# A transformer trunk on eight cores: the own block kept in reversed order through layer one

**Profile.** The page is one execution under the profiler, slowest core; times in us unless marked ns, Lnnn a source line. Parts: engine busy times, 40 slices in busy tenths (PEclk is TensorE's granted clock), DMA queues, the critical chain, the costliest instruction groups (busy, mean ns, idle before and its releaser), DMA issues.

```text
span 491.9 us, 6635 instructions; the slowest of 8 cores (484.2 to 491.9 us)
## 1 busy us (share of the span) xinstructions
PE 477.9 (97%) x2480; PEld 402.2 (82%) x2480; DVE 335.4 (68%) x540; ACT 300.5 (61%) x472; POOL 56.2 (11%) x39
## 2 busy tenths in 40 slices
PE   6999999999999999999999999999999899999995
PEld 5887899888898888888888888888787587678984
DVE  1595899838645665678345464688646997787895
ACT  3693778634353445654437584867528967658773
POOL 0000000063920000097600000000000000000000
PEclk8899999999999999999999999999999999999999
DMA  6971255000310005000345554636529668546481
GB/s 194 272 231 42 70 180 173 9 0 1 128 45 1 0 1 171 2 0 1 108 174 201 187 186 131 256 129 208 176 68 319 199 231 277 192 146 197 151 317 46
DMA packets 21362, 66.64 MB, mean 135 GB/s; under 512 B 4051, under 2 KB 4435, under 8 KB 20947
## 3 DMA queue, kind: packets, MB, share of 16 engines
q1 hardware_dynamic: 21187, 66.22, 41.0%
q10 hardware_dynamic: 144, 0.01, 0.0%
HBM read 65.69 MB, written 0.52 MB: 135 GB/s over the span
## 4 chain that ended last, share of the span: by engine, by line
PE 90%; DMA 5%; DVE 2%; ACT 1%; issue 1%; DVEq 0%; SPq 0%; ACTq 0%
PE Z L440 15%; PE Z L442 15%; PE Z L441 15%; PE S L418 4%; PE Z L461 3%; PE Z L463 3%; PE Z L462 3%; PE S L597 3%; DMA w_raw<-in_mem_kv 3%; PE S L617 2%; DMA w_raw<-in_a_in 2%; PE Z L564 2%; PE Z L563 2%; PE Z L562 2%; PE S L761 1%; PE S L777 1%
## 5 line engine op out<-in xcount | busy, mean ns | idle before, releaser
L1376 DVE TENSOR_TENSOR w_lo<-w_raw,w_hi 128x1024 fp32r<-128x1024 f32 x107 | 127.9, 1230 | 40.1 <-ACT w_hi L898 39.8
L898 ACT ACTIVATE w_hi<-w_raw 128x1024 fp32r<-128x1024 f32 x107 | 108.8, 1055 | 23.1 <-DMA w_raw<-in_mem_kv 9.1
L440 PE MATMUL Z<-w_hi,XS 128*128 128x512 f32 x192 | 78.4, 408 | 0.0
L442 PE MATMUL Z<-w_hi,XS 128*128 128x512 f32 x192 | 75.0, 391 | 0.0
L441 PE MATMUL Z<-w_lo,XS 128*128 128x512 f32 x192 | 74.9, 390 | 0.0
L1999 POOL TENSOR_TENSOR E<-E,T 128x512 f32<-128x512 f32 x14 | 23.9, 1705 | 183.8 <-ACT E L1017 183.3
L442 PEld LDWEIGHTS Z<-w_hi,XS 128*128 128x128 f32 x192 | 36.0, 188 | 7.7
L441 PEld LDWEIGHTS Z<-w_lo,XS 128*128 128x128 f32 x192 | 36.2, 188 | 6.5 <-issue 0.2
L440 PEld LDWEIGHTS Z<-w_hi,XS 128*128 128x128 f32 x192 | 36.2, 188 | 6.5 <-issue 0.2
L440 PE MATMUL Z<-w_hi,MHI 128*128 128x512 f32 x64 | 28.0, 437 | 2.7 <-DVE w_lo L1376 2.7
L1503 DVE TENSOR_TENSOR E<-CW 128x512 f32<-128x512 f32 x28 | 26.8, 999 | 0.0
(11 more groups left out here) (303 smaller groups left out, 1067.5 us busy)
## 6 DMA issues: line engine op xcount, KB each, us to landing
w_raw<-in_a_in SPq DMA_DIRECT2D x39, 512.0 KB, 3.6
w_raw<-in_b_in SPq DMA_DIRECT2D x24, 512.0 KB, 4.3
w_raw<-in_mem_kv SPq DMA_DIRECT2D x16, 512.0 KB, 4.2
w_raw<-in_a_out SPq DMA_DIRECT2D x12, 512.0 KB, 3.3
w_raw<-in_b_out SPq DMA_DIRECT2D x12, 512.0 KB, 5.7
x_raw<-in_x SPq DMA_DIRECT2D x7, 512.0 KB, 14.6
w_raw<-in_kv SPq DMA_DIRECT2D x4, 512.0 KB, 5.1
MT<-in_memt SPq DMA_DIRECT2D x1, 1024.0 KB, 4.6
```

The lines of the kernel that those rows point to most:

```text
L440: mm(bank(j), hi(k), wh, start=(n == 0), stop=False)
L442: ins = mm(bank(j), lo(k), wh, start=False, stop=end)
L898: A(w_hi[slot(u)][:, :, :], w_raw[slot(u)][:, :, :], ACT.Copy).then_inc(s_w_hi, 1)
L1376: TT(w_lo[slot(u)][:, :, :], w_raw[slot(u)][:, :, :], w_hi[slot(u)][:, :, :].bitcast(F32), ALU.subtract)\
```

**Timings so far.**

- time, median of 3 executions (lowest to highest): 491.29 us (490.53 to 508.37)
- the profiled execution: its own time: 493.7 us
- its slowest core's span, from first to last instruction: 491.9 us (cores: 484.2 to 491.9)
- TensorE matmuls busy: 477.9 us, 97% of the span
- VectorE busy: 335.4 us, 68%
- ScalarE busy: 300.5 us, 61%
- GpSimd busy: 56.2 us, 11%
- share of TensorE in the chain that ended last: 90% (DMA 5%, VectorE 2%, ScalarE 1%)
- granted clock of TensorE, mean: 0.992 on the slowest core, 0.991 to 1.000 on all

**Task.**

```python
log_f = logaddexp(log(lb), log1p(-lb) + log_sigmoid(f_pre))
k = (1.0 - lb) * sigmoid(-f_pre)
q = silu(q_pre)
# S_t = diag(f_t) S_{t-1} + k_t v_t^T ;  o_t = S_t^T q_t
o = rms_norm(o) * out_norm_g * silu(g_main)
o_mem = memory_attention(mq, mem_n, w_mem_kv[layer]) * silu(g_mem)
y = concatenate([o, o_mem]) @ w_out
h = h + rms_norm(y) * post_norm_g
```

**Patch.** The own block's 128 columns of x are written reversed when x is split, and the sum of squares that gives each token's norm is written reversed for the same columns. Queries, keys, gates, values and outputs of the own block are then all in reversed order in layer one, so the writes and reads that reversed them become plain ones, and the permutation of the values and its copy are gone. `o_turn` transposes the own block's output with `flip` in the identity's place. Splitting one write into parts turns one instruction into two or three in `x_high`, `x_low` and the last sum of squares.

```diff
@@ -33,6 +33,7 @@
 HALF = 512
+OWN = HALF - P
 HEADS = 8
@@ -410,12 +411,12 @@
-            def turn(name, blocks, wait):
+            def turn(name, blocks, wait, back=()):
...
                 for i, b in enumerate(blocks):
-                    ins = nc.tensor.transpose(out[:, i * P:(i + 1) * P], b, ident[:, :])
+                    ins = nc.tensor.transpose(out[:, i * P:(i + 1) * P], b, (flip if i in back else ident)[:, :])
                 ins.then_inc(s_side, 1)
@@ -483,7 +484,7 @@
                 for half in range(2):
-                    mm(begin(("ss", half)), ones[:, :], SQ[:, 1, 0, half * HALF:(half + 1) * HALF], start=True, stop=True)\
+                    mm(begin(("ss", half)), ones[:, :], SQ[:, 0, 0, half * HALF:(half + 1) * HALF], start=True, stop=True)\
                         .then_inc(s_side, 1)
@@ -598,14 +599,6 @@
-            def turned_values(b):
-                def work():
-                    job_taken(pe, JOB[f"v{b}"] + TB - 1)
-                    pe.wait_ge(s_flip, 1)
-                    out = begin(("vr", b))
-                    mm(out, flip[:, :], VW[:, 1, b * HALF:(b + 1) * HALF], start=True, stop=True).then_inc(s_side, 1)
-                return work
-
             def state(b):
@@ -624,8 +617,6 @@
                     side_taken(pe, ("lv", b, LEVELS - 2), ("lv", b, LEVELS - 1), ("st", b))
-                    if w:
-                        side_taken(pe, ("vr", b))
                     pe.wait_ge(s_qc, b + 1)
@@ -643,7 +634,7 @@
                 for i in range(4 * b):
-                    between = ({0: [level(0, 7)], 1: [state(0)], 3: [turned_values(0)], 4: [mix(0, 0)], 6: [mix(0, 1)]}, {},
+                    between = ({0: [level(0, 7)], 1: [state(0)], 4: [mix(0, 0)], 6: [mix(0, 1)]}, {},
                                {2: [kd_turn(4)]}, {3: [kd_turn(5)]})[i]
@@ -707,9 +698,11 @@
                 def work():
+                    pe.wait_ge(s_flip, 1)
                     src = [O[:, w, (2 * i + k) * P:(2 * i + k + 1) * P] if i < 4 else
                            OM[:, w, (2 * (i - 4) + k) * P:(2 * (i - 4) + k + 1) * P] for k in range(2) for w in range(2)]
-                    turn(("oT", i), src, lambda: side_taken(pe, ("mo", 0), ("mo", 1)) if i >= 4 else pe.wait_ge(s_gate, 2 + 2 * (i // 2)))
+                    turn(("oT", i), src, lambda: side_taken(pe, ("mo", 0), ("mo", 1)) if i >= 4 else pe.wait_ge(s_gate, 2 + 2 * (i // 2)),
+                         back=(1, 3))
                 return work
@@ -721,7 +714,7 @@
             xw = window_x(xhi), window_x(xlo)
-            pair("mq", *xw, {0: [turned_values(1)], 1: [mix(1, 0)], 4: [mix(1, 1)]})
+            pair("mq", *xw, {1: [mix(1, 0)], 4: [mix(1, 1)]})
             pair("gm", *xw, {4: [mq_turn(0)], 5: [mq_turn(1)]})
@@ -909,10 +902,12 @@
-            def x_high(k):
+            def x_high(k, first=0):
                 act.wait_ge(s_x_in[k], 16)
-                A(XS[:, :, 0, k, :], x_raw[:, k, :].rearrange("p (a n) -> p a n", a=2), ACT.Copy, scale=pre_col[:, 0, k:k + 1])\
-                    .then_inc(s_xhi, 1)
+                if not first:
+                    A(xhi[0][:, k, :], x_raw[:, k, 0:HALF], ACT.Copy, scale=pre_col[:, 0, k:k + 1])
+                A(xhi[1][:, k, 0:OWN], x_raw[:, k, HALF:HALF + OWN], ACT.Copy, scale=pre_col[:, 0, k:k + 1])
+                A(xhi[1][:, k, OWN:][:, ::-1], x_raw[:, k, HALF + OWN:], ACT.Copy, scale=pre_col[:, 0, k:k + 1]).then_inc(s_xhi, 1)
@@ -924,8 +919,7 @@
             A(w_hi[0][:, 0], w_raw[0][:, 0], ACT.Copy).then_inc(s_w_hi_half, 1)
-            act.wait_ge(s_x_in[0], 16)
-            A(XS[:, 1, 0, 0, :], x_raw[:, 0, HALF:], ACT.Copy, scale=pre_col[:, 0, 0:1]).then_inc(s_xhi, 1)
+            x_high(0, HALF)
             x_high(1)
@@ -1021,10 +1015,6 @@
-            def turned_copy(b):
-                side_full(act, ("vr", b))
-                side_read(A(VW[:, 1, b * HALF:(b + 1) * HALF], side(("vr", b)), ACT.Copy), ("vr", b))
-
             def o_copy(b, w):
@@ -1039,7 +1029,6 @@
                 if b:
-                    turned_copy(0)
                     act.wait_ge(s_q, 4)
@@ -1184,7 +1173,6 @@
-            turned_copy(1)
             o_copy(1, 0)
@@ -1380,10 +1368,13 @@
-            def x_low(k):
+            def x_low(k, first=0):
                 dve.wait_ge(s_xhi, k + 1)
-                STT(XS[:, :, 1, k, :], x_raw[:, k, :].rearrange("p (a n) -> p a n", a=2), pre_col[:, 0, k:k + 1],
-                    XS[:, :, 0, k, :].bitcast(F32), ALU.mult, ALU.subtract).then_inc(s_xlo, 1)
+                for half, a, b in ((0, 0, HALF), (1, 0, OWN))[1 if first else 0:]:
+                    STT(xlo[half][:, k, a:b], x_raw[:, k, half * HALF + a:half * HALF + b], pre_col[:, 0, k:k + 1],
+                        xhi[half][:, k, a:b].bitcast(F32), ALU.mult, ALU.subtract)
+                STT(xlo[1][:, k, OWN:][:, ::-1], x_raw[:, k, HALF + OWN:], pre_col[:, 0, k:k + 1],
+                    xhi[1][:, k, OWN:].bitcast(F32)[:, ::-1], ALU.mult, ALU.subtract).then_inc(s_xlo, 1)
@@ -1397,9 +1388,7 @@
             TT(w_lo[0][:, 0], w_raw[0][:, 0], w_hi[0][:, 0].bitcast(F32), ALU.subtract).then_inc(s_w_lo_half, 1)
-            dve.wait_ge(s_xhi, 1)
-            STT(XS[:, 1, 1, 0, :], x_raw[:, 0, HALF:], pre_col[:, 0, 0:1], XS[:, 1, 0, 0, :].bitcast(F32), ALU.mult, ALU.subtract)\
-                .then_inc(s_xlo, 1)
+            x_low(0, HALF)
             x_low(1)
@@ -1416,7 +1405,8 @@
             dve.wait_ge(s_xacc, 3)
-            TT(SQ[:, 1, 0, :], SQ[:, 1, 0, :], SQ[:, 1, 1, :], ALU.add).then_inc(s_xacc, 1)
+            TT(SQ[:, 0, 0, 0:SEQ - P], SQ[:, 1, 0, 0:SEQ - P], SQ[:, 1, 1, 0:SEQ - P], ALU.add)
+            TT(SQ[:, 0, 0, SEQ - P:][:, ::-1], SQ[:, 1, 0, SEQ - P:], SQ[:, 1, 1, SEQ - P:], ALU.add).then_inc(s_xacc, 1)
             dve.wait_ge(s_first, 16 * 2)
@@ -1437,7 +1427,7 @@
                 TT(T[:, 1, j // 2, 1, h, :], s[:, :, 0, :], bc(R[:, PAST:PAST + P], 2), ALU.mult)
-                ins = TT(T[:, 0, j // 2, 1, h, ::-1], s[:, :, 1, :], bc(R[:, PAST + P:], 2), ALU.mult)
+                ins = TT(T[:, 0, j // 2, 1, h, :], s[:, :, 1, :], bc(R[:, PAST + P:], 2), ALU.mult)
                 job_read(ins, JOB["q"] + j)
@@ -1469,7 +1459,7 @@
                 STT(T[:, 0, h // 4, 0, h % 4, :], FE[h][:, w[0]], oml[:, h:h + 1], FT[h % 2][:, w[0]], ALU.mult, ALU.mult)
-                STT(T[:, 1, h // 4, 0, h % 4, ::-1], FE[h][:, w[1]], oml[:, h:h + 1], FT[h % 2][:, w[1]], ALU.mult, ALU.mult).then_inc(s_fk, 1)
+                STT(T[:, 1, h // 4, 0, h % 4, :], FE[h][:, w[1]], oml[:, h:h + 1], FT[h % 2][:, w[1]], ALU.mult, ALU.mult).then_inc(s_fk, 1)
@@ -1482,7 +1472,7 @@
                                              ALU.mult, ALU.add)
-                nc.vector.tensor_tensor_scan(CW[:, 1, h % 4, ::-1], one.to_broadcast([P, P]), FT[h % 2][:, PAST + P:], 0.0,
+                nc.vector.tensor_tensor_scan(CW[:, 1, h % 4, ::-1], one.to_broadcast([P, P]), FT[h % 2][:, PAST + P:][:, ::-1], 0.0,
                                              ALU.mult, ALU.subtract).then_inc(s_fcum, 1)
@@ -1513,8 +1503,7 @@
                     side_full(dve, ("o", 0, 1))
-                pt = PT[:, :, 1, ::-1] if w else PT[:, :, 0, :]
-                side_read(TT(pt, side(("dg", b, w)).rearrange("p (h t) -> p h t", h=4), bc(ident[:, :], 4), ALU.mult), ("dg", b, w))
+                side_read(TT(PT[:, :, w, :], side(("dg", b, w)).rearrange("p (h t) -> p h t", h=4), bc(ident[:, :], 4), ALU.mult), ("dg", b, w))
@@ -1522,7 +1511,7 @@
                 if half == P:
-                    ins = COPY(PT2[:, :, ::-1], side(name).rearrange("p (h t) -> p h t", h=4))
+                    ins = COPY(PT2[:, :, :], side(name).rearrange("p (h t) -> p h t", h=4))
                 else:
@@ -1532,8 +1521,7 @@
                         nc.vector.memset(pad[:, w:w + 1], 0.0)
-                        start, sign = (P - 1, -1) if w else (half, 1)
-                        pt = strided(PT[:, 0, w, :], start, (2 * P, 4), (2 * half * sign, n), (sign, half))
+                        pt = strided(PT[:, 0, w, :], 0 if w else half, (2 * P, 4), (2 * half, n), (1, half))
                         ins = nc.vector.copy_predicated(
@@ -2002,7 +1990,7 @@
                 GT(T[:, 1, b, 1], T[:, 1, b, 1], CW[:, 0], ALU.mult)
-                GT(T[:, 1, b, 0, :, ::-1], T[:, 0, b, 1], CW[:, 1], ALU.mult).then_inc(s_qc, 1)
+                GT(T[:, 1, b, 0], T[:, 0, b, 1], CW[:, 1], ALU.mult).then_inc(s_qc, 1)
```

**Effect.** About level: a run takes 0.46% less time than it did.

| | before | after |
|---|---|---|
| time, median of all executions | 491.32 us (14) | 488.76 us (14) |
| ratio to before, 95% interval | | 0.9954, 0.9935 to 0.9974 |
| profiled execution: its own time | 493.7 us | 488.15 us |
| its slowest core's span | 491.9 us (core 6) | 486.3 us (core 2) |
| spans of its cores | 484.2 to 491.9 us | 482.5 to 486.3 us |

A few executions of either kernel ran with one die at a lower granted clock (up to 557.7 us); the ratio leaves them out.

A forecast was written before the change was run, and what follows sets the result against it. The prediction took TensorE to bound the kernel nearly everywhere. Two permutations removed, 1.7 us together, with the added pieces off the path, gave 491.3 - 1.7 = 489.6 us; with a little lost to weights, 489.8 us, range 488.4 to 491.4.

The forecast's parts named there:

- TensorE bounds the kernel where the change acts, so its stream is what counts: Nearly everywhere in the kernel: TensorE is 90% of the chain that ended last; its wait for weights' low parts is 3.0 us.
- The sum, 1.7 us off: TensorE's stream: two permutations of the values removed, 0.86 us each, both on the chain, taking 491.3 to 489.6 us.
- The 0.2 us that the prediction gave back for weights that come no earlier: TensorE may then wait for weights that come no earlier, losing a little: 489.8 us said in place of 489.6 us.
- The transposes with the other permutation and the plain accesses change nothing: Transposes with the other permutation have the same shape, priced at no difference; plain in place of reversed accesses bring nothing.
- The pieces of x add 0.3 to 0.4 us a block on either engine: Start, ScalarE and VectorE: three pieces per split add 0.3 to 0.4 us for each of eight blocks, about 3 us.
- So nothing of this reaches the path: Start: last sum of squares slips from 39.4 to about 43 us, before TensorE takes it up at 45.75 us.
- The strongest way to the other side, slow reversed float32r writes: Slow reversed writes push the sum of squares some 3 us past 45.75 us, delaying the query projection: about 493 us.

**Why the prediction was right in its sum, and where a step of it missed.**

The main cause of the gain: TensorE's stream lost two matmuls that put the own block's values in reversed order, 0.86 us each, and nothing took their place. With these alone taken out, the kernel before became 1.6 us faster (0.3 to 2.8 us); with them put back, the changed kernel took 0.9987 of the time of the kernel before (0.9964 to 1.0009); with each done five times over, the kernel before took 0.86 us more for each further one. The change measured 2.3 us, interval 1.3 to 3.2 us.

*TensorE bounds the kernel where the change acts, so its stream is what counts.* Right. Between the diagonal scores of the first and of the second half of the heads, matmuls that every kernel here has, the time fell from 105.52-105.56 us to 104.62-104.67 us on every core, and from there to the post-norm of layer one by 0.9 us again. A permutation is a float32 matmul 512 wide, and the chain shows it as two instructions with 0.86 us together. The Trainium skill says in FP8 and Floating Point Precision, under TensorE Precision Notes, that true FP32 takes four passes through the array, and in TensorE: Matmul & The Clock Gate, under "Wait — 56ns, not 53.3ns?", that warm matmuls of 512 columns start 215.7 ns apart; my estimate from the two is 0.863 us, and the trace has 0.86 us.

*The sum, 1.7 us off.* It lies inside the interval and a little under the middle. The two stretches give 0.9 us each, 1.8 us. The mean of the cores' spans gives 486.2 - 484.5 = 1.7 us for the change and 486.2 - 484.4 = 1.8 us for the permutations' removal alone. Behind the first diagonal scores the rest of the span, mean of the eight cores, is 388.7 to 389.1 us in the four profiled kernels that do each permutation once, and 386.8 and 387.4 us in the two without. The 0.2 us that the prediction gave back for weights that come no earlier isn't seen in these means. The 2.3 us of the slowest core holds about half a microsecond that these means don't confirm. It lies inside the interval; whether it is more than chance in the starts and in the transfers of weights was not settled.

*The transposes with the other permutation and the plain accesses change nothing.* Right: 272 ns both, and 0.34 us for the plain write against 0.35 us for the reversed one. With all reversed accesses kept and the permutations gone, both stretches of TensorE's work were as short as in the changed kernel, to 0.03 us.

*The pieces of x add 0.3 to 0.4 us a block on either engine, about 3 us in all, and none of it reaches the path, since the sum of squares has 6.3 us of slack.* The first half is nearly right in size: 0.37 us a block on ScalarE, and on VectorE 0.27 us, a little under the range. The sum of squares slipped less: its slack shrank by about 1.5 us in the mean of the cores, in place of some 3 us. The 6.3 us was that of the slowest core; on another core of the kernel before it was 3.7 us, so 3 us more would only just have fitted there. "So nothing of this reaches the path" is the step that missed. The prediction looked at one consumer, the sums, and at one core. The first matmul on block 1 of x is a consumer without slack wherever TensorE has finished block 0, and on those cores the pieces are on the chain: 3.15 us from landing to matmul became 3.77 to 3.79 us, and it was 3.78 us with the pieces alone, none of them reversed. It didn't show in the time because the metric is the slowest core, and the slowest core of all seven profiled kernels is one whose chain begins with the first weights and whose TensorE began at a low granted clock; there the pieces hide. That the sum held all the same was luck in this step. Cut into six pieces, x raised the mean of the cores by 1.1 us and the slowest core's time by nothing that can be measured (ratio 1.000, 0.998 to 1.0019). That the slowest core is always such a one isn't shown: in one of twelve executions with six pieces its mean granted clock was 1.000.

What a further piece costs is its fixed part. The pieces of ScalarE follow each other at 0.85 / 4 = 0.21 us for 32 columns, 0.30 us for 128 and 0.51 us for 384: about 0.9 ns a column and 0.18 us beside it. The Trainium skill has for ScalarE from SBUF to SBUF 224 cycles and one a column, at 1.2 GHz (VectorE: DVE Perf Modes, "The TRN2 errata — SBUF-src ops pay a fixed extra latency per instruction"); by that, I estimate 0.21, 0.29 and 0.51 us, and the trace agrees (0.21, 0.30 and 0.51 us).

*The strongest way to the other side, slow reversed float32r writes.* It didn't come about: on ScalarE the 128-wide piece takes 0.30 us to the next step reversed, and 0.30 us plain; on VectorE it is 0.26 to 0.27 us both ways.

**What to carry to other kernels.**

A permutation that is applied to a product can be moved to where a transpose already multiplies by an identity, if all that lies between can work in the other order. There it cost nothing here (272 ns a transpose either way), and the stream of the bounding engine lost a matmul 512 wide each time. Before a cost beside the bounding engine is called hidden, go through every consumer of what it delays, and every core: the slack read on the slowest core (6.3 us) was that of a core that started late, and another had 3.7 us. And where starts and transfers differ by several microseconds from core to core, a change of 1 or 2 us is measured by the distance between two landmarks of the bounding engine, not by spans.

**What the runs showed that I had not expected.**

The cores of one execution get going several microseconds apart, and the slowest core is mostly the one that started worst, not one with more work: in five of the seven profiled kernels it is the one that reached the first diagonal scores last. Waits for weights further on add to it, as the 7.46 us transfer of the kernel before did. Busy time and granted clock of TensorE in the first 18 us of the slowest core before and after (PE, PEld, DVE, ACT, POOL busy us, PE clock, DMA share, GB/s):

```profile
0.00:18.00 18.00, 13.75 (x51) 11.89 (x52) 5.54 (x8) 6.86 (x8) 0.68 (x5) 0.81 0.75 202
```

```profile
0.00:18.00 18.00, 14.17 (x57) 12.38 (x58) 6.10 (x13) 7.73 (x14) 0.68 (x5) 0.91 0.77 209
```

On both, TensorE had finished its 14 opening matmuls by 7.0 us and then stood waiting for the first weights, 3.2 us before and 2.8 us after. The pairs of block 0 that followed took 0.85 us and later 0.46 us, which are the two levels of the clock, 1.2 and 2.4 GHz; the change came at 16 us before and at 13 us after. Cores whose granted clock stayed at 1.00 there reached the first diagonal scores at 95.2 to 96.6 us, and those with 0.81 at 100.6 and 100.7 us (kernel before): 4.0 to 5.5 us, about twice the whole change. How much of that is the clock and how much the later weights was not separated; on the slowest core before, six pairs at 0.85 us in place of 0.46 us are 2.3 us of it, by my estimate.
